# The second layer's middle modulation vectors, moved from the first router to the second mixer's blocks

## What was changed

Block (1, 1) is wanted two pieces at a time in the second mixer's blocks 1 to 4, after the block's three projections' weights and before its piece of block (1, 2). TensorE multiplies them there after the third projection; ScalarE copies the row in block 5, TensorE turns it in block 5 and VectorE adds the bias in block 6. The spreading of `g_m` over the partitions, on TensorE and VectorE, goes from block 3 or 4 to block 6 or 7. The broadcast copy of the 1024 values (`cact`) is made a second time at the second mixer's start. In the first router the three groups of modulation products go; the one filler matmul that the second layer's router had there now stands in both. The early loads of the first layer's expert output weights are tied to the up pieces of experts 0 and 2 instead of the modulation piece 0 and expert 0.

```diff
@@ the order of the ring @@
             want_row("a_out", I["a_w_out"][0], k)
-        for kc in range(KC):
-            want_ada(1, 1, kc)
         want_experts(0)
...
             want_cols("b_in", I["b_w_in"][0], 256 * j, q)
+            if 1 <= f < 5:
+                for kc in range(2 * f - 2, 2 * f):
+                    want_ada(1, 1, kc)
             for kc in range(ADA_V[f], ADA_V[f + 1]):
                 want_ada(1, 2, kc)
@@ sync engine @@
-                for l, (some, rest) in enumerate(((piece_of["ada", 1, 1, 0], piece_of["up", 0, 0, 0]),
+                for l, (some, rest) in enumerate(((piece_of["up", 0, 0, 0], piece_of["up", 0, 2, 0]),
@@ tensor engine: ada, ada_turn @@
-                        pe.wait_ge(*at("norm_v", "mix0", "gated", 0, 1))
+                        pe.wait_ge(*at("act_c", 1))
+                        pe.wait_ge(*at("b_raw", 0))
...
-                    pe.wait_ge(*at("route_v", 0, "fixed", 0))
+                    pe.wait_ge(*at("b_u", 0))
@@ tensor engine: router, mixer_b, moe @@
-                if l == 0:
-                    for kc in range(2):
-                        ada(1, 1, kc)
...
                     proj(b[:, 0:T], i0 + 3 * f + 2)
-                    if f == 3:
+                    if 1 <= f < 5:
+                        for kc in range(2 * f - 2, 2 * f):
+                            ada(1, 1, kc)
+                    if f == 5:
+                        ada_turn(1, 1)
+                    if f == 6:
                         pe.wait_ge(*at("x_part", 1, 1))
                         spread(1, 0, YB[2:4])
...
-                if l == 0:
-                    for kc in range(2, 5):
-                        ada(1, 1, kc)
-                else:
-                    keep_busy(WB[0], 1)
+                keep_busy(WB[0], 1)
...
-                if l == 0:
-                    for kc in range(5, KC):
-                        ada(1, 1, kc)
...
-                    if l == 0 and e_ == 1:
-                        ada_turn(1, 1)
...
-                            pe.wait_ge(*at("ada_col", 1, 1))
@@ vector engine: mixer_b, moe @@
+                ve.tensor_copy(cact, ca.unsqueeze(2).to_broadcast([P, KC, 32])).then_inc(*mark("act_c", 1))
...
-                    if f == 4:
+                    if f == KC - 1:
                         spread(1, 0, None)
...
+                    if f == 6:
+                        ada_col(1, 1)
...
-                        if l == 0 and e_ == 1:
-                            ada_col(1, 1)
@@ scalar engine: mixer_b, moe @@
+                    if f == 5:
+                        ada_row(1, 1)
...
-                if l == 0:
-                    ada_row(1, 1)
```

## The computation

```python
c_act = jax.nn.silu(c)
for i in range(DEPTH):                       # DEPTH = 2
    mods = (c_act @ ada_w[i] + ada_b[i])[:, None, :]
    sh_m, sc_m, g_m, sh_f, sc_f, g_f = jnp.split(mods, 6, axis=-1)
    h = x * (1.0 + sc_m) + sh_m
    y = conformer_conv(h, ...) if i % 2 == 0 else short_gated_conv(h, ...)
    x = layer_norm(ALPHA * x + (1.0 + g_m) * y, mix_ln_g[i], mix_ln_b[i])
    h = x * (1.0 + sc_f) + sh_f
    y = hierarchical_moe(h, ...)             # 32 experts, 1024 -> 512 -> 1024
    x = layer_norm(ALPHA * x + (1.0 + g_f) * y, ffn_ln_g[i], ffn_ln_b[i])

def short_gated_conv(h, w_in, w_dw, w_out):  # the second mixer
    gb, gc, v = jnp.split(h @ w_in, 3, axis=-1)
    u = causal_depthwise_conv(gc * v, w_dw)
    return (gb * u) @ w_out
```

## Baseline

| what | value |
|---|---|
| time, median of 3 runs | 2518.2 us (2517.45 to 2522.53) |
| the profiled execution's own time | 2517.89 us |
| its span | 2516.0 us |
| TensorE busy | 2408.5 us (96%) |
| VectorE busy | 1427.6 us (57%) |
| ScalarE busy | 891.2 us (35%) |
| moved by DMA | 710.44 MB, mean 282 GB/s |
| chain that ended last | PE 68%, DMA 17%, DVE 8%, issue 4%, ACT 3% |

### One profiled run, no edit

The page is one execution under the profiler, slowest core; times in us unless marked ns, Lnnn a source line. Parts: engine busy times, 40 slices in busy tenths (PEclk is TensorE's granted clock), DMA queues, the critical chain, the costliest instruction groups (busy, mean ns, idle before and its releaser), DMA issues.

```text
span 2516.0 us, 37456 instructions
## 1 busy us (share of the span) xinstructions
PE 2408.5 (96%) x14898; PEld 1736.4 (69%) x14899; DVE 1427.6 (57%) x2523; ACT 891.2 (35%) x1570; POOL 309.2 (12%) x377
## 2 busy tenths in 40 slices
PE   6999999998999999998899999999999999999998
PEld 4664444443785444443588899988888889998887
DVE  6573333232676333232466786676676678676667
ACT  2251111111332111111244475544444446545443
POOL 0210001000000001000000123430010012244001
PEclk8999999999999999999999999999999999999999
DMA  9999999999887999999947554444744756444381
GB/s 396 378 370 419 420 419 420 420 419 420 291 306 321 420 419 419 419 420 420 382 154 248 180 185 135 145 141 151 251 167 137 265 165 190 129 140 162 132 270 51
DMA packets 246338, 710.44 MB, mean 282 GB/s; under 512 B 11794, under 2 KB 165138, under 8 KB 189586
## 3 DMA queue, kind: packets, MB, share of 16 engines
q1 hardware_dynamic: 243810, 704.94, 73.6%
q10 hardware_dynamic: 2352, 3.06, 0.4%
HBM read 705.46 MB, written 1.05 MB: 281 GB/s over the span
## 4 chain that ended last, share of the span: by engine, by line
PE 68%; DMA 17%; DVE 8%; issue 4%; ACT 3%; POOL 1%; SPq 0%; DVEq 0%; ACTq 0%; POOLq 0%
DMA ring<-in_e_w_up_dram 15%; PE w L1379 12%; PE y L1135 11%; PE w L1128 11%; PE w L1053 6%; PE w L1397 6%; PE w L1127 6%; PE w L1056 3%; DVE wsp L1771 2%; DMA ring<-in_ada_w_dram 2%; PE y L1433 1%; ACT wsp L1761 1%; PE w L1326 1%; ACT arena L3038 1%; PE w L1203 1%
## 5 line engine op out<-in xcount | busy, mean ns | idle before, releaser
L1771 DVE TENSOR_TENSOR wsp<-ring,wsp 128x1024 fp32r<-128x1024 f32 x452 | 558.2, 1245 | 280.9 <-ACT wsp L1761 279.9
L1761 ACT CAST wsp<-ring 128x1024 fp32r<-128x1024 f32 x452 | 467.7, 1047 | 269.9 <-PE w L1128 97.4
L1379 PE MATMUL w<-ring,arena 128*64 128x512 f32 x2048 | 462.6, 598 | 49.2 <-DMA ring<-in_e_w_up_dram 49.2
L1379 PEld LDWEIGHTS w<-ring,arena 128*64 128x64 f32 x2048 | 149.6, 137 | 315.2 <-issue 309.1
L1128 PE MATMUL w<-hx,wsp 128*128 128x512 f32 x1344 | 348.2, 391 | 0.0
L1128 PEld LDWEIGHTS w<-hx,wsp 128*128 128x128 f32 x1344 | 246.9, 189 | 44.5
L1053 PE MATMUL w<-hx,wsp 128*128 128x256 f32 x1984 | 263.3, 286 | 2.4 <-ACT arena L3002 1.7
L1053 PEld LDWEIGHTS w<-hx,wsp 128*128 128x128 f32 x1984 | 245.8, 191 | 15.0 <-issue 9.0
L1135 PE MATMUL y<-wsp,zsp 128*128 128x512 f32 x1008 | 248.4, 395 | 6.1 <-DVE wsp L1771 4.5
L2346 DVE TENSOR_TENSOR ht<-w,ht 128x256 f32<-128x256 f32 x64 | 39.6, 619 | 367.1 <-ACT ht L2911 367.1
L2911 ACT ACTIVATE ht<-w 128x256 f32<-128x256 f32 x64 | 40.0, 625 | 585.1 <-PE w L1379 585.1
(11 more groups left out here) (370 smaller groups left out, 2921.5 us busy)
## 6 DMA issues: line engine op xcount, KB each, us to landing
ring<-in_e_w_gate_dram SPq DMA_DIRECT2D x128, 1024.0 KB, 13.6
ring<-in_e_w_up_dram SPq DMA_DIRECT2D x128, 1024.0 KB, 15.7
ring<-in_e_w_down_dram SPq DMA_DIRECT2D x112, 1024.0 KB, 13.6
ring<-in_ffn_in_dram SPq DMA_DIRECT2D x88, 1024.0 KB, 6.9
ring<-in_ada_w_dram SPq DMA_DIRECT2D x48, 1024.0 KB, 14.9
ring<-in_w_in_dram SPq DMA_DIRECT2D x48, 1024.0 KB, 5.3
ring<-in_ffn_out_dram SPq DMA_DIRECT2D x44, 1024.0 KB, 6.9
ring<-in_b_w_in_dram SPq DMA_DIRECT2D x12, 1024.0 KB, 10.1
```

The source lines that it names most:

```text
L1379: ins = pe.matmul(b[64 * c:64 * c + 64, :], xg[:, u, kc, x0:x0 + CAP], r4[:, k, :, 256 * c:256 * c + 256], start=kc == 0, stop=kc == KC - 1)
L1761: ac.copy(shaped(halves(i)[0], u.shape), u.cut(ring[:, u.piece % NSLOT, :])).then_inc(*mark("w_high", i))
L1771: ve.tensor_tensor(shaped(lo, u.shape), u.cut(ring[:, u.piece % NSLOT, :]), shaped(hi, u.shape).bitcast(F32), ALU.subtract).then_inc(*mark ...
```

## Timing with the edit

New time over old: 1.0079, so slower.

The changed kernel takes 2539.78 us (2536.86 to 2541.09, 4 runs), the kernel before 2519.19 us (2517.45 to 2522.53, 4 runs): a ratio of 1.0079, with a 95% interval of 1.0061 to 1.0096. It is slower by 20.6 us, outside the predicted range of 2508 to 2527 us. The profiled execution's span went from 2516.0 to 2538.1 us.

The account below looks back on a forecast made before the run. TensorE and transfers meet around the first router, then up-weight transfers bound the expert stage; TensorE and VectorE are full in the second mixer. Some 5 us gained against 5 us paid sums to about zero: 2517.5 us, range 2508 to 2527.

Parts of the forecast that it names:

- The gain at the first router: First router to end of first expert stage: without modulation work, 2.3 + 3.0, some 5 us gained.
- the ring fills and stands still until the router is done: First router: eight-piece ring fills with first experts' weights, so the whole 20 us of removed traffic cannot be gained.
- a router at the full clock: First router: a little more than the some 5 us gain if the router is quicker at a full clock.
- I take 5 us as paid: Second mixer: TensorE's eight pieces cost 7.4 us plus a turn of about 1 us; 5 us counted as paid.
- the end of each block, where VectorE leads, would hide some: Second mixer's block tails: can hide some of TensorE's 7.4 us; hiding most would make the kernel faster (faster: 0.33).
- The blocks' transfers run dry behind eight slots and add another 5 to 8 us: Second mixer: strongest way to slower, transfers run dry, adding 5 to 8 us, 2526 us (slower: 0.27).
- 4.5 MB in 10.5 us: Second mixer's blocks: their transfers grow to up to 4.5 MB in some 10.5 us.

## Review

### Why the prediction was wrong

The main cause: eight more pieces in an eight-slot ring made the second mixer's own weights be issued 7 to 24 us later, because each transfer waits for the slot of the piece eight places before it, in one fixed order. Of the three pieces for the mixer's blocks 4 and 5, two were issued at 687.20 instead of 668.76 us and the third at 692.14 instead of 685.06; of those for blocks 6 and 7, two at 715.44 instead of 691.04 and the third at 722.67 instead of 705.87. Waits of 15.1, 5.0 and 11.2 us for transfers then stood in the chain of waits, and the stretch from the first expert stage's end to the end of the second mixer's output product grew from 114.5 to 138.0 us. The rest of the kernel gave back 1.3 us; the profiled span grew by 22.1 us, the time by 20.6 us.

With the ring's old order put back, and the moved pieces in two places of their own, these waits were gone: the time fell from 2539.78 to 2530.25 us and the stretch from 138.0 to 130.9 us. That is not all of the loss. With no transfer of the moved pieces at all the stretch was still 125.0 us, 10.5 us more than before, which is the price of the moved work. The 5.9 us between 125.0 and 130.9 us remain in the variant with its own two places, in whose chain one new wait of 11.3 us stands, for the moved pieces themselves.

- **The gain at the first router: right in size, hidden in the profile.** The prediction read it from the second expert stage, whose router had no modulation work: 24.3 us from the output product to the first up product's second half, and 439.0 us from there to the last expert's. Measured were 24.4 and 438.9 us, against 26.5 and 442.0 before, a gain of 5.3 us; a second profile of the kernel before gave 26.5 and 442.0 us again. That it would be no more than that, because the ring fills and stands still until the router is done, was right too: the traffic at 180 to 200 us fell from 418 to 173 GB/s. A little more was hoped for from a router at the full clock; instead the granted clock at 160 to 200 us fell from 1.00 to 0.86 and 0.80. In the profiled execution 4.0 us of the gain went to a later start, as TensorE's clock dipped at 120 to 140 us; the second profile of the kernel before showed a smaller dip as well, with a start 1.65 us later.
- **"I take 5 us as paid" for TensorE's products in the second mixer: too small.** With the eight transfers taken out and all products kept, the kernel took 2527.04 us (2520.47 before) and the stretch 125.0 us, 10.5 us more than before. The chain holds all 7.4 us of products, the turn (0.44 us), and a spreading of `g_m` of 3.47 us instead of 1.78. The prediction hoped that the end of each block, where VectorE leads, would hide some; in the sum nothing was hidden. By this alone the change would have lost 6.6 us.
- **"The blocks' transfers run dry behind eight slots and add another 5 to 8 us": named as the way to slower, but mis-sized, and left out of the sum.** This is the step that failed: the sum put the second mixer's waits for transfers at nothing. With the transfers kept and seven of eight products cut to 32 columns the kernel took 2540.55 us and the stretch 137.3 us, 22.8 us more than before with hardly a product left (the turn and the spreading stayed). The two prices do not add (10.5 us without the transfers, 22.8 us without most products, 23.5 us with both), so the products fit into the time in which the mixer waits for weights.
- **Why it was mis-sized: it was reckoned as a rate, 4.5 MB in 10.5 us, and is a matter of order.** With a quarter of the pieces' bytes in the same slots the kernel took 2535.24 us and the stretch still 134.5 us: six of eight megabytes less gave 3.5 us back. With all the bytes and all the products, but the pieces in two places outside the ring, it took 2530.25 us and the stretch 130.9 us; no wait for the mixer's weights was left, and their issues came again at 664.95 and 689.06 us. A slot with mixer weights is held over two blocks, since a piece serves two; it comes free when VectorE has split the piece's second half. Before, the first piece for block 4 took a slot that is freed by the split for block 1's first projection, nine projections ahead of its use. With two more pieces per block it takes one freed by the split for block 3's second projection, two projections ahead. That is some 6 us of TensorE's time at 2.88 us for a projection (1.92 + 0.96 us in the chain), and the mixer's weight pieces took 11.5 us from issue to landing (median, 640 to 770 us). The third piece for blocks 4 and 5 has a free slot, but stands in the queue behind a modulation piece that waits for the split for block 3's third projection. When the slots come free, six pieces are issued within 5.4 us (687.20 to 692.57), and the last of them lands after 15.1 us; with a quarter of the moved pieces' bytes it lands after 11.5 us.

What stays open: with the two places outside the ring one new wait of 11.3 us stood in the chain, for the moved pieces themselves. What the placement would cost with those pieces also in time was not tried, and neither was another order of the pieces in the eight slots, so the order and the two additional places are not told apart.

### What to carry to other kernels

Before work is moved into a stage that a ring feeds, number the pieces and write beside each which piece's slot it takes, when that one is released, and what stands ahead of it in the queue; count the lead in units of work, and compare it with what a transfer takes from issue to landing. A stretch with free bandwidth in the windows (253 GB/s at 680 to 700 us here, of 420) can have no free slot: the average says nothing about it. And when an engine waits for transfers, taking away its work changes nothing (0.7 us of the stretch here for some 5.8 us of products), so both parts have to be taken away one at a time before either is blamed.

### What the runs showed of the hardware that was not expected

The same instructions on TensorE ran at different granted clocks in different executions: the mean at 120 to 140 us was 1.00 and 0.91 in two profiles of the kernel before and 0.84 in the changed one, with TensorE busy 19.95 to 20.00 of 20 us in each, so in the last two a part of that window was at the lower of the two levels, 1.2 instead of 2.4 GHz. The output product behind it started at 141.52, 143.17 and 145.49 us. In the second profile of the kernel before the output product was 1.65 us late, the first expert stage's last product 1.67 us, the second mixer's output product 1.65 us, and the span longer by 1.8 us: here the early delay was carried to the end. A gain of this size can't be read from the end times of two single profiles.

At the first router the granted clock followed the change. In both profiles of the kernel before, with the modulation products there, it was 1.00 at 160 to 180 and at 180 to 200 us; in the changed kernel and its four variants it was 0.80 to 0.93 in these windows. The second layer's router, which had no such products before, shows 0.76 at 760 to 780 us in the kernel before. That the products kept the clock up is what these runs suggest; no run put them back alone.
